# Cross attention: query blocks two to seven multiplied in halves between the attention steps of the first three heads

**Profile.** How to read it: one execution, slowest core, us unless ns; L and a number is a source line. 1 busy time by engine, 2 the same in 40 slices (tenths; PEclk the granted TensorE clock), 3 DMA queues, 4 the chain that set the end, 5 groups by cost and what they waited for, 6 DMA issues and landing times.

```text
span 2231.6 us, 31209 instructions
## 1 busy us (share of the span) xinstructions
PE 2156.6 (97%) x11281; PEld 1772.5 (79%) x11281; DVE 1132.0 (51%) x2003; ACT 1004.3 (45%) x1950; POOL 794.7 (36%) x347
## 2 busy tenths in 40 slices
PE   5999999999989999999999999999999999999998
PEld 4788888788887888888887887777777787777776
DVE  5799999565442457452436532222286623222374
ACT  5768787752343433222223434444633434444631
POOL 2511111444464134444443333332343433333342
PEclk9999999999999999999999999999999999999998
DMA  3212111423333122223322222222223222222221
GB/s 142 91 57 63 64 61 62 142 85 97 101 124 95 39 76 85 95 94 95 103 94 100 89 77 71 67 76 67 85 93 120 87 83 75 69 67 68 85 95 57
DMA packets 51732, 189.32 MB, mean 85 GB/s; under 512 B 6564, under 2 KB 7204, under 8 KB 51108
## 3 DMA queue, kind: packets, MB, share of 16 engines
q1 hardware_dynamic: 48096, 175.13, 24.4%
q10 hardware_dynamic: 2452, 6.88, 0.8%
q0 software_dynamic: 1072, 5.77, 0.7%
HBM read 185.66 MB, written 2.10 MB: 84 GB/s over the span
## 4 chain that ended last, share of the span: by engine, by line
PE 78%; DVE 10%; ACT 4%; DVEq 3%; issue 2%; POOL 2%; DMA 0%; ACTq 0%; POOLq 0%
PE bank L350 21%; PE bank L352 20%; PE bank L351 20%; PE bank L951 2%; PE bank L994 2%; POOL weight_lo L382 1%; PE bank L977 1%; DVE wide_region L2264 1%; ACT wide_region L1078 1%; DVE wide_region L2267 1%; ACT weight_hi L376 1%; PE bank L425 1%; PE bank L609 1%; PE bank L915 1%; PE bank L830 1%
## 5 line engine op out<-in xcount | busy, mean ns | idle before, releaser
L382 POOL TENSOR_TENSOR weight_lo<-weight_slots,weight_hi 128x1024 fp32r<-128x1024 f32 x277 | 676.4, 2442 | 1020.5 <-ACT weight_hi L376 1015.1
L376 ACT ACTIVATE weight_hi<-weight_slots 128x1024 fp32r<-128x1024 f32 x272 | 288.0, 1059 | 778.5 <-PE bank L352 694.3
L350 PE MATMUL bank<-h_hi,weight_hi 128*128 128x512 f32 x1144 | 461.5, 403 | 2.3 <-issue 1.0
L351 PE MATMUL bank<-h_lo,weight_hi 128*128 128x512 f32 x1144 | 446.1, 390 | 0.0
L352 PE MATMUL bank<-h_hi,weight_lo 128*128 128x512 f32 x1136 | 443.5, 390 | 0.0
L350 PEld LDWEIGHTS bank<-h_hi,weight_hi 128*128 128x128 f32 x1144 | 214.8, 188 | 49.8 <-issue 3.1
L352 PEld LDWEIGHTS bank<-h_hi,weight_lo 128*128 128x128 f32 x1136 | 213.2, 188 | 45.8
L351 PEld LDWEIGHTS bank<-h_lo,weight_hi 128*128 128x128 f32 x1144 | 215.2, 188 | 40.5 <-issue 0.5
L382 POOL TENSOR_TENSOR head_weight_lo<-weight_slots,head_weight_hi 128x1024 fp32r<-128x1024 f32 x28 | 67.3, 2406 | 280.4 <-DVE v_region L1728 133.0
L350 PE MATMUL bank<-h_hi,head_weight_hi 128*128 128x512 f32 x336 | 139.2, 414 | 5.4 <-DVE h_lo L399 2.8
L2233 DVE RECIPROCAL small<-small 128x1 f32<-128x1 f32 x128 | 20.5, 160 | 230.2 <-ACT attention_work L1521 230.2
(11 more groups left out here) (491 smaller groups left out, 4484.4 us busy)
## 6 DMA issues: line engine op xcount, KB each, us to landing
weight_slots<-weights SPq DMA_DIRECT2D x328, 512.0 KB, 3.4
wide_region<-cmp_w ACTq DMA_DIRECT2D x2, 2048.0 KB, 8.6
v_region<-ssm_bc POOLq DMA_DIRECT2D x8, 256.0 KB, 4.4
residual<-x_in POOLq DMA_DIRECT2D x1, 2048.0 KB, 9.0
out<-normed SPq DMA_DIRECT2D x4, 512.0 KB, 2.7
residual<-x_in SPq DMA_DIRECT2D x2, 512.0 KB, 5.1
residual<-x_in ACTq DMA_DIRECT2D x2, 512.0 KB, 9.8
v_region<-mem_in POOLq DMA_DIRECT2D x1, 1024.0 KB, 5.1
```

What stands on the lines that cost most here:

```text
L350: pe.matmul(to, w_h[:, k, :], hi[:, k, 0:width], start=(k == 0), stop=False)
L351: pe.matmul(to, w_h[:, k, :], lo[:, k, 0:width], start=False, stop=False)
L376: act.activation(parts[0][s % 2], slot[s], ACT.Copy).then_inc(w_hi[s], 1)
L382: eng.tensor_tensor(parts[1][at], slot[s], parts[0][at].bitcast(F32), ALU.subtract).then_inc(w_lo[s], 1)
```

**Starting point.**

| | before |
|---|---|
| median of 3 runs (lowest, highest) | 2235.05 us (2233.2, 2238.94) |
| profiled execution: its time, its span | 2234.29 us, 2231.6 us |
| TensorE products, busy | 2156.6 us, 97% of the span |
| VectorE / ScalarE / GpSimd, busy | 1132.0 (51%) / 1004.3 (45%) / 794.7 us (36%) |
| chain that ended last, share of TensorE | 78% |

**Reference program.**

```python
def memory_cross_attention(h, mem_n, w_xq, w_xkv, w_xo):
    q = (h @ w_xq).reshape(bsz, seqlen, XA_HEADS, XA_HEAD_DIM)
    k, v = jnp.split(mem_n @ w_xkv, 2, axis=-1)
    ...
    s = jnp.einsum('blhd,bmhd->bhlm', q, k).astype(F32) * (XA_HEAD_DIM ** -0.5)
    p = jax.nn.softmax(s, axis=-1)
    o = jnp.einsum('bhlm,bmhd->blhd', p, v.astype(F32)).astype(h.dtype)
    return o.reshape(bsz, seqlen, D_MODEL) @ w_xo
```

**Change tried.** Before the attention only query blocks 0 and 1 are multiplied. Blocks 2 to 7 are cut into halves of 12 products, and half n stands in attention step n, behind the scores of that step and ahead of its transposes. Scores of steps 0 to 13 use banks 2 and 3 alone, since 0 and 1 hold the query blocks; steps 14 and 15 use 0 and 1. The first score of a head waits for the copies of its two query blocks. ScalarE copies block b in attention step 2b-2 (even steps 2 to 12), behind the output rounding of that step and ahead of its exponential, and `ahead`, the rounding of the weight block two places on, goes with it.

```diff
+        def xa_bank(i):
+
+            return bank[2 + i % 2 if i < 14 else i - 14]
...
-            both(pe, Q_XQ, HX_HI, HX_LO, S_HX)
-            for s in range(4):
-                pe.wait_ge(evac_done[s], Q_XQ + 2)
+            gemm(pe, Q_XQ, 0, HX_HI, HX_LO, T, S_HX)
+            gemm(pe, Q_XQ, 1, HX_HI, HX_LO)
+
+            def xq_half(n):
+                blk = 2 + n // 2
+                gemm(pe, Q_XQ + blk // 4, blk % 4, HX_HI, HX_LO, part=range(4 * (n % 2), 4 * (n % 2) + 4))
 
             def xa_score(i):
                 h, j = divmod(i, TT)
-                if i >= 4:
-                    pe.wait_ge(xa_exp, i - 3)
+                if j == 0:
+                    for blk in (2 * h, 2 * h + 1):
+                        pe.wait_ge(evac_done[blk % 4], Q_XQ + blk // 4 + 1)
+                if 2 <= i < 14:
+                    pe.wait_ge(xa_exp, i - 1)
                 for k in range(2):
-                    mm = pe.matmul(bank[i % 4][:, 0:MEM], QX[:, 2 * h + k, j * P:(j + 1) * P],
+                    mm = pe.matmul(xa_bank(i)[:, 0:MEM], QX[:, 2 * h + k, j * P:(j + 1) * P],
                                    KX[:, 2 * h + k, :], start=(k == 0), stop=(k == 1))
                 mm.then_inc(xa_scores, 1)
...
             for i in range(XH * TT + 3):
                 if i < XH * TT:
                     xa_score(i)
+                if i < 12:
+                    xq_half(i)
                 if 2 <= i < XH * TT + 2:
                     xa_turn(i - 2)
                 if i >= 3:
...
-            for blk in range(KT):
+            def xa_queries(blk):
                 ahead(act, Q_XQ + blk // 4, blk % 4)
                 copy_out(act, Q_XQ + blk // 4, blk % 4, QX[:, blk, :], XD ** -0.5)
+
+            xa_queries(0)
+            xa_queries(1)
...
-                act.activation(XP[at], bank[at][:, 0:MEM], ACT.Exp, bias=NMAX[:, at:at + 1],
+                act.activation(XP[at], xa_bank(i)[:, 0:MEM], ACT.Exp, bias=NMAX[:, at:at + 1],
                                accum_out=RSUM[:, at:at + 1]).then_inc(xa_exp, 1)
...
             for i in range(XH * TT + 4):
                 if i >= 4:
                     xa_round(i - 4)
+                if i in range(2, 14, 2):
+                    xa_queries(1 + i // 2)
                 if i < XH * TT:
                     xa_exponent(i)
...
-                    dve.tensor_reduce(NMAX[:, at:at + 1], bank[at][:, 0:MEM], AX.X, ALU.max,
+                    dve.tensor_reduce(NMAX[:, at:at + 1], xa_bank(i)[:, 0:MEM], AX.X, ALU.max,
                                       negate=True).then_inc(xa_max, 1)
```

**Estimate beforehand.** TensorE was taken to bound the kernel where the change acts; waits 6.5, draining and refilling 0.4, turns 1.1, less 0.2 for softmax, gave +7.8 us. Forecast 2242.8 us, range 2239.0 to 2246.5.

**Effect.** New time over old: 1.0033, so close to no change.

The changed kernel takes 2244.28 us (median of 6 runs, 2241.61 to 2246.55), the kernel before 2235.99 us (2233.2 to 2239.22). The ratio is 1.0033 with a 95% interval of 1.0022 to 1.0045: slower, by 8.3 us at the medians. That it is slower is clear of the noise; whether by more than 0.3% is not, since the interval reaches from 0.22% to 0.45%.

A forecast was written before the change was run, and what follows sets the result against it.

The forecast's parts named there:

- Where the path lies: Where the change acts: TensorE bounds the kernel, the same products run reordered, and only number and length of waits count.
- The old wait: Ahead of the first score: weight rounding (1.06 us) and query copy (0.58 us) on ScalarE; 1.78 us stays, behind block 1.
- The three new waits: First scores of heads 1, 2, 3: each waits 2.16 us for ScalarE's late query copy; three times 6.5 us.
- draining and refilling: TensorE at the three new waits: 0.4 us added on top of their 6.5 us.
- Turning between attention and weight products: TensorE in the attention: twelve turns, next start after 0.32 us instead of 0.22, some 1.1 us in all.
- The sum: Whole change: 6.5 + 0.4 + 1.1 - 0.2 = +7.8 us.
- the early wait on softmax: Early in the attention: about 0.2 us of waiting for softmax goes away.
- The strongest objection: ScalarE's three copies finish while TensorE works on values; waits under 1 us each, 2238 us, not slower; no separate chance given.

**Why the prediction was right.**

The main cause of the slowdown is three waits of TensorE, 1.95 us of idle each, ahead of the first score of heads 1, 2 and 3: the head's second query block is multiplied only one step earlier, and ScalarE copies it behind an output rounding, which waits for the value products of that step, and behind a weight rounding. With ScalarE's copy moved ahead of both roundings, and all else as in the change, the time fell from 2244.28 us, 1.0033 of the kernel before, to 2237.48 us, 1.0012 of it. With two more blocks multiplied ahead, so that no head waits, it was 2232.39 us, 0.9991 of it. A second, smaller cause is TensorE's clock, which fell to half behind two of these waits in the profiled execution, for 3.35 us.

Point by point:

- **Where the path lies.** The prediction took TensorE as the bound, with nothing removed and only waits to count. That holds: the number of products is the same, and nearly all of the difference was found as idle time or a low clock on TensorE.
- **The old wait stays.** It was said that the wait of 1.78 us ahead of the first score, for a weight rounding and a copy, only moves to block 1. It is there, at 1.78 us.
- **The three new waits.** Foreseen at 2.16 us of idle each, 6.9 us in all with draining and refilling. Measured are 1.95 us of idle, and 2.12 us from where the score would have started: 6.4 us. The operations named are the right ones: with the weight rounding alone taken off the queue ahead of the copy each wait became 1.01 us, with the output rounding taken off as well 0.3 us was left in all three together. The term was a little large, mainly because the output rounding was counted at its whole 0.38 us: the weight rounding starts 0.28 us after it. The idle time adds up as 0.04 + 0.28 + 0.94 + 0.69 = 1.95 us, where 0.10 + 0.38 + 0.96 + 0.72 was forecast. The 0.4 us for draining and refilling was forecast from no row; the runs show 3 x 0.17 us, the difference between 2.12 and 1.95 us.
- **Turning between attention and weight products.** This term was mis-sized: 1.1 us were forecast, from one place where a next start came 0.1 us late. A step of four score products (0.87 us) and 12 weight products (12 x 0.227 us) takes 3.62 us from the first score to the transposes behind them, 0.03 us more than the sum, so twelve turns cost some 0.4 us.
- **The clock.** This term was missing, and it is the largest error of the sum. The clock in the attention stood at 1.0 before, and the forecast left it there. In the changed kernel it fell to half behind two of the three waits, and each fall cost 1.65 to 1.70 us (steps of 5.27 and 5.32 us instead of 3.62). In a second execution it fell behind one. With throwaway products in the waits, which leaves the waits as long as they are, it fell behind none, and the stretch from the first query product to the output projection shrank from 91.1 to 87.9 us.
- **The sum.** Waits 6.4, clock 3.35, turns 0.4, less 0.2 for the early wait on softmax: 9.95 us, against 9.9 us measured on the stretch. That the forecast of 7.8 us came near the 8.3 us of the medians is in part luck: waits and turns were put some 1.2 us too high, and the 3.35 us of the clock were left out. The times also hold falls of the clock elsewhere in the program. In the profiled pair the span grew by 8.7 us: 1.8 us ahead of the stretch, where the changed kernel has a fall at 105 us and the kernel before has none, 9.9 us in it, and 3.0 us less behind it, where the kernel before has falls at 1704 and 2175 us and the changed one has none at those places.
- **The strongest objection** was that ScalarE would get the copies done while TensorE works on values, for 2238 us. Its queue does not let it: the copy's block was finished at 712.9 us, and the copy started at 715.2 us. For 0.51 us of that time ScalarE stood idle, with the output rounding next in its queue waiting for the value products. The Trainium skill, "PSUM — Partial Sum Buffer", section "Engine vs sequencer instructions", says that ScalarE's queue is a strict FIFO; the trace agrees, as this idle time with a copy ready behind it shows. With the copy issued first the objection comes nearly true, at 2237.48 us.

What is left with the copy issued first, 2.2 us on the stretch, is about 0.9 us of later score starts (3 x 0.3 us), 0.4 us of turns and 0.8 us of a new wait for VectorE's normalization. These shares are read from that trace and were not tested one by one.

That the clock falls because of the idle wait is argued from counts. It fell at 3 of 6 waits of 1.95 us and at 3 of 3 that were lengthened to 4.61 us, at none of 3 filled with throwaway products, none of 3 shortened to 1.01 us, and none of 7 of 1.78 us ahead of the first score. Waits of 1.89 to 2.57 us elsewhere in the program had a fall in 21 of 40 cases. What decides between two equal waits of 1.95 us stays open, and three filled waits are too few to show that filling prevents a fall.

**What to carry to other kernels.**

Work that is moved between the steps of a pipeline brings its evacuation along: look not only at when the product is finished but at what stands ahead of its copy in the copying engine's queue, and at how soon the consumer comes. Issue the copy that somebody waits for ahead of prefetch work (here the weight rounding), or finish the block several steps early; the first gave most of the loss back, the second all of it. Where TensorE is already busy throughout, interleaving has only the old idle time to win, here 2 us, so three waits of 2 us are a bad bargain.

**What the runs showed of the hardware that was not expected.**

An idle time of 1.95 us inside work that was otherwise dense was followed by a fall of the clock to half in 3 of 6 cases, at a cost of 1.65 and 1.70 us in the two that a full step followed. In two of them the fall came 1 us after work had begun again, so a slow stretch may come from a wait though the two are not adjacent. One kernel's time varies along with such falls: 28 runs of the kernel before reach from 2232.18 us, at a mean granted clock of 0.996, to 2239.81 us, at 0.992. That spread is as large as the effect studied here.

VectorE's normalization of a 128x256 tile in SBUF takes 0.35 us, but 2.13 us where it began 0.37 us after GpSimd's 2.35 us subtraction, whose end it then followed by 0.15 us; in the changed kernel three of 16 took 2.18 to 2.31 us. The Trainium skill, "SBUF — State Buffer", section "SBUF: two separate sides", says that VectorE, in a two-port mode, and GpSimd share a pair of ports as an exclusive lock, held for a whole instruction. The trace agrees: all three ended 0.14 to 0.15 us after a subtraction of GpSimd that had begun before them. Which mode they ran in no run shows. Before the change the two did not meet in the attention (all 16 took 0.35 us), since GpSimd's one subtraction of that time had ended before the first normalization; interleaving brings them together, which cost 1.15 us in the kernel with two more blocks ahead.
